# Attention scores from 64-row by 64-column tiles of TensorE, with the queries kept once and no zeros

## The chip, the cores and the metric

The kernel runs as one program on all 8 cores of one Trainium2 chip. The time is the device time of one execution in microseconds, taken from the slowest core. Each core computes 64 of the 512 tokens; no core waits for another, but all of them read the same weights from the chip's memory.

## The reference

One decoder block on x (512 tokens by 1024 channels, float32): a projection, a short gated convolution, a differential attention with 8 heads, two gated output products, a layer norm, a channel mixer that picks single experts out of 16384 by product keys, and a second layer norm. The part that the change touches is the scores of the attention:

```python
# q, k: (batch, 512, 8 heads, 2 components, 64 dims), after a partial rotation
s = jnp.einsum('bqhcd,bkhcd->bhcqk', q_blk, kf) * HEAD_DIM ** -0.5
s = jnp.where(mask, s, -jnp.inf)
p = jax.nn.softmax(s, axis=-1)
a = p[:, :, 0] - lam * p[:, :, 1]
out = jnp.einsum('bhqk,bkhe->bqhe', a, vf)
```

Each head has two components of 64 dimensions, and each component has scores of its own: a score sums over 64 dimensions, not over the 128 that a head has in all.

## The kernel before

Each engine has a program written out by hand, and semaphores tie them together. There is no scheduler: an engine runs its instructions in the order of its method (`tensor`, `scalar`, `vector`, `pool`, `sync`). Weights and x come as 112 panels of 128 by 1024 float32 in pairs of 1 MB, in the order in which TensorE uses them, into a ring of 24 slots. SyncE issues the load of a pair (L165) once TensorE has counted the slots' last users in `ring.used`.

The order on TensorE, in the method `tensor` of `Mixers`, is this:

- `keep_clock` (L468): 9 products of the zeros in `qT`, while the first panels are on their way. They wait for the memset of `qT` on VectorE (L755).
- `key(0)` to `key(3)`, the query block, `key(4)`, `key(5)`. A key is 24 matmuls of 128 by 512 (L454) for one head: both components of all 512 tokens, the head's 128 dimensions on the 128 partitions. The queries are turned (L281, `turn_queries`) before the last 8 matmuls of `key(5)`, and ScalarE copies them out of PSUM into `qT` (L683).
- `score(0)` and `score(1)`, then `own_block("b")` (L184, 128x64 tiles: the two halves of the columns go to the two halves of the partitions), `key(6)`, `turn_probs(0)`, `key(7)`, `turn_probs(1)`, `conv_part(0)` and `conv_part(1)` (L481 with 64 columns of weights, L491 with 32), `score(2)` and `score(3)`, `conv_part(2)` and `conv_part(3)`, `turn_probs(2)`, the gate blocks and so on to the values (L557, L574), the output products (L184) and the first layer norm, whose result is `x1`.

`score(pair)` computes two heads ("parities"), two components each, for the 64 own tokens: four matmuls (L505) with 64 columns of weights and 512 streamed key columns. Component c goes to bank 2 * (pair % 2) + c of the four banks of `scores`, parity p to partitions 64 p to 64 p + 63. The weights are `qT[:, component, j, 64 tokens]` with all 128 partitions: the partitions of the other component hold zeros, so a sum over 128 dimensions gives the 64 that count. That is why `qT` is [128, 2, 4, 128], is cleared by L755 and is filled by two ScalarE copies, one for each half of the partitions. TensorE has two matmul records for each float32 matmul, so that a `score` has 8 records.

VectorE takes the scores (`maxima`, L813), ScalarE the exponentials (L648), VectorE the difference (L829), TensorE turns it (`turn_probs`, L281). `key(6)` waits on the first pair's `scores_read` (L436), as it writes into their bank; `score(2)` waits on `k_ready` 8, the rotated eighth key (L794).

After `x1` comes the second half, the class `Peer`: the queries of the product keys, the top 16 of them on VectorE (L1177 to L1203), and 128 indirect DMAs on GpSimd (L1034) that gather 128 rows of 4 KB each from `u_tab` and `v_tab`. VectorE takes dot products with the rows of `u_tab` (L1218), and TensorE sums those of `v_tab` (L1099).

Of the kernel before, what the change touches and what calls it, by code (L numbers as in the profile page):

```python
# [23 lines left out]
F32 = mybir.dt.float32  # L24
# [3 lines left out]
ACT = mybir.ActivationFunctionType  # L28
# [4 lines left out]
P = 128  # L33
D = 1024
T = 512
OWN = T // CORES
# [6 lines left out]
PAIRS = HEADS // 2  # L43
HD = 64
# [6 lines left out]
HALF_ROT = ROT_DIM // 2  # L51
# [23 lines left out]
KEY_SLOTS = 6  # L75
# [62 lines left out]
def tiles(nc, ctx, *named, side="left"):  # L138
    return [ctx.enter_context(nc.sbuf_tensor(name, shape, dtype, side=side)) for name, shape, dtype in named]
# [151 lines left out]
class Mixers:  # L291
# [9 lines left out]
    def __init__(self, nc, ctx, a, shared):  # L301
# [20 lines left out]
        with ExitStack() as first:  # L322
            (self.mask, self.trig, self.kT, self.k_partner, self.q_rows, self.q_rot, self.qT, self.scores_in, self.a_rows,
             self.stat) = tiles(
                nc, first, ("mask", [P, T], F32), ("trig", [P, 2, self.ANGLES], F32), ("kT", [P, KEY_SLOTS, T], F32),
                ("k_partner", [P, T], F32), ("q_rows", [P, 2 * PAIRS, HD], F32),
                ("q_rot", [P, 4, 2 * PAIRS, HALF_ROT], F32), ("qT", [P, 2, PAIRS, P], F32),
                ("scores_in", [P, 2, 2, T], F32), ("a_rows", [P, 2, T], F32), ("stat", [P, 2, 10], F32), side="right")
        with ExitStack() as second:
            (self.axT, self.conv, self.conv_T, self.gate, self.o_rows, self.subln, self.yT, self.mergedT) = tiles(  # L330
# [80 lines left out]
    def tensor(self, pe):  # L411
        nc, shared = self.nc, self.shared
        ring, proj, turn, scores = shared.ring, shared.proj, shared.turn, shared.scores
# [15 lines left out]
        def key(head, between=None, place=0):  # L429

            name = f"k{head}"
            out = self.key_bank(head)
            if head in (4, 5):
                proj.wait_free(pe, name)
            elif head >= 6:
                pe.wait_ge(self.scores_read, 2)  # L436
            high, low = (by[:, head % 2] for by in (self.wk_hi, self.wk_lo))
            passes = ((high, self.x_hi), (low, self.x_hi), (high, self.x_lo))

            order = [(c, n) for n in (0, 2, 1) for c in range(DT)]  # L440
            if head == 0:
                order.sort(key=lambda cn: (cn[0] // 2 + (cn[1] > 0), cn[1] == 0, cn[1], cn[0]))
            pe.wait_ge(self.wk_hi_taken, head + 1)
            for at, (c, n) in enumerate(order):
                if between and at == place:
                    between()
                if n == 1:
                    pe.wait_ge(self.wk_lo_taken, head + 1)
                if head == 0 and n == 0:
                    pe.wait_ge(self.x_hi_taken, c // 2 + 1)  # L450
                if head == 0 and n == 2:
                    pe.wait_ge(self.x_lo_taken, c // 2 + 1)
                by, x = passes[n]
                last = nc.tensor.matmul(out, by[:, P * c:P * c + P], x[:, c], start=(at == 0), stop=(at == len(order) - 1))  # L454
            last.then_inc(ring.used, 1 + TT if head == 0 else 1)
# [9 lines left out]
        def keep_clock(out, operand, count):  # L465

            for _ in range(count):
                nc.tensor.matmul(out[:, 0:2 * P], operand[:, 0:P], operand, start=True, stop=True)  # L468
# [26 lines left out]
        def score(pair):  # L495

            shared.turn.wait_read(pe, "q")
            pe.wait_ge(self.k_ready, 8 if pair >= 2 else 2 * pair + 2)
            if pair >= 2:
                pe.wait_ge(self.scores_read, 2 * pair - 2)  # L500
            for component in range(2):
                for parity in range(2):
                    head = 2 * pair + parity
                    half, j = head // PAIRS, head % PAIRS
                    last = nc.tensor.matmul(  # L505
                        scores[OWN * parity:OWN * parity + OWN, 2 * (pair % 2) + component],
                        self.qT[:, component, j, OWN * half:OWN * half + OWN], self.kT[:, head % KEY_SLOTS], start=True, stop=True)
            last.then_inc(self.scored, 1)

        def turn_probs(pair):  # L510
# [4 lines left out]
            return self.own[:, c]  # L515

        pe.wait_ge(self.qT_clear, 1)
        keep_clock(turn["q"], self.qT[:, 0, 0:2].rearrange("p a n -> p (a n)"), 9)
        key(0, spread_rows, 6)
        for head in range(1, 4):  # L520
            key(head)
# [2 lines left out]
        key(4)  # L524
        key(5, turn_queries, 2 * DT)
        score(0)
        score(1)
        own_block("b", own_tokens)
        key(6)
# [3 lines left out]
        conv_part(0)  # L533
        conv_part(1)
        score(2)
        score(3)
        conv_part(2)
# [13 lines left out]
        for c in range(DT):  # L551
# [4 lines left out]
            for n, (rows, probs, tile) in enumerate(passes):  # L556
                last = nc.tensor.matmul(scores[:, c % 4], rows[:, tile, P * c:P * c + P], probs[:, tile], start=(n == 0),  # L557
                                        stop=(n == len(passes) - 1))
# [8 lines left out]
        for pair in range(PAIRS):  # L567
            for c in range(DT):
                if pair == 0:
                    pe.wait_ge(self.axT_ready, c + 1)  # L570
                for parity in range(2):
                    head = 2 * pair + parity
                    panel = ring.panel(pe, FIRST[f"v{head}"])
                    last = nc.tensor.matmul(out[OWN * parity:OWN * parity + OWN, P * pair:P * pair + P],  # L574
                                            self.axT[:, c, OWN * head:OWN * head + OWN], panel[:, P * c:P * c + P],
                                            start=(c == 0), stop=(c == DT - 1))
# [48 lines left out]
    def scalar(self, act):  # L625
        nc, shared = self.nc, self.shared
        ring, proj, turn = shared.ring, shared.proj, shared.turn

        def wk_high(head):

            panel = ring.panel(act, FIRST[f"k{head}"])
            if head >= 2:
                act.wait_ge(ring.used, DONE[f"k{head - 2}"])
            nc.scalar.activation(self.wk_hi[:, head % 2], panel, ACT.Copy).then_inc(self.wk_hi_taken, 1)  # L634
# [43 lines left out]
        product_out("q", self.q_rows[:].rearrange("p a n -> p (a n)"), (ring.used, DONE["q"]))  # L678
        bank = shared.wait_turned(act, "q")
        act.wait_ge(self.qT_clear, 1)  # L680
        for component in range(2):
            rows = slice(HD * component, HD * component + HD)
            last = nc.scalar.activation(self.qT[rows, component], bank[rows].rearrange("p (j n) -> p j n", j=PAIRS),  # L683
                                        ACT.Copy)
        last.then_inc(turn.reading("q"), 1)
        wk_high(6)
        act.wait_ge(self.lam_ready, 1)
        nc.scalar.activation(self.lam[:, 2:4], self.lam[:, 0:2], ACT.Exp).then_inc(self.lam_exp, 1)
# [19 lines left out]
        bank = shared.wait_turned(act, "z")  # L708
# [3 lines left out]
        for c in range(DT):  # L712
            act.wait_ge(shared.ax_done, c + 1)
            nc.scalar.activation(self.axT[:, c], shared.scores[:, c % 4], ACT.Copy).then_inc(self.axT_ready, 1)
            if c == 4:

                bank = shared.wait_turned(act, "halo").rearrange("p (j t n) -> p j t n", j=4, t=P // TILE)
# [7 lines left out]
        for part in range(2):  # L725
            bank = shared.wait_turned(act, f"merged{part}")[:, 0:2 * P]
# [653 lines left out]
```

## Time and profile before

| what | us |
|---|---|
| runs of the kernel before | 418.07, 420.11, 442.25 (median 420.11) |
| the profiled execution, its own time | 417.97 |
| its span on the slowest core (core 4), from the first to the last instruction | 416.2 |
| around the span | 1.8 |
| spans of the eight cores | 408.5 to 416.2 |
| PE busy, PE loads busy, DVE busy, ACT busy, POOL busy | 280.7, 173.6, 208.9, 64.7, 175.1 |

The profile shows one execution, on core 4 unless another is named. In a timeline a row gives the start, the busy time, the engine, the line, the operation, what is written and read, the shape, the number of instructions that were merged into the row, and in brackets the idle time before it with what ended it. The end of a matmul is modelled: where matmuls of one kind follow one another, the distance of their starts tells what they cost, and the mean of one does not.

### The profile page before, as it was taken

What the parts mean: (1) busy time and instruction counts of PE and PEld (TensorE: products, weight loads), DVE (VectorE), ACT (ScalarE), POOL (GpSimd) and SP (SyncE); (2) the same over time, 40 slices, a digit from 0 to 9 for tenths busy, and PEclk for the clock granted to TensorE, in tenths of its full rate; (3) what the DMA queues carried; (4) which work ended last, traced back from release to release, by engine and by line L of the source; (5) the groups of instructions that cost most, each with busy time, mean ns of one, the idle gap of its engine ahead of it and who ended that gap; (6) DMA issues with size and microseconds to landing.
All of it is one profiled execution on the core that took longest, in us unless ns stands there. A gap on an engine that the chain in (4) does not pass through costs nothing.

```text
span 416.2 us, 5101 instructions; the slowest of 8 cores (408.5 to 416.2 us)
## 1 busy us (share of the span) xinstructions
PE 280.7 (67%) x1998; PEld 173.6 (42%) x1998; DVE 208.9 (50%) x480; ACT 64.7 (16%) x108; POOL 175.1 (42%) x149
## 2 busy tenths in 40 slices
PE   7999999999999999988414185507730076300673
PEld 5685747878348875365201052404310032100331
DVE  3698996643110321228359973779147710387103
ACT  4333043422212220111114110001100000000000
POOL 4263140450000000003758876677567765666420
PEclk9899999999899999989955586857995579855898
DMA  7999999999999879993999899999999999999981
GB/s 191 308 341 339 335 335 350 339 323 357 303 367 349 304 309 336 349 328 96 337 329 314 236 288 313 345 322 347 316 341 322 320 319 328 305 309 352 322 296 38
DMA packets 29154, 128.57 MB, mean 309 GB/s; under 512 B 4025, under 2 KB 4669, under 8 KB 22218
## 3 DMA queue, kind: packets, MB, share of 16 engines
q0 software_dynamic: 18592, 67.14, 49.7%
q1 hardware_dynamic: 10240, 60.90, 43.0%
q8 instruction: 16, 0.26, 0.2%
q10 hardware_dynamic: 298, 0.20, 0.2%
q14 instruction: 8, 0.07, 0.0%
HBM read 127.96 MB, written 0.26 MB: 308 GB/s over the span
## 4 chain that ended last, share of the span: by engine, by line
PE 48%; DMA 22%; issue 11%; DVE 10%; POOL 5%; another core or an unknown queue 2%; ACT 0%; POOLq 0%; DVEq 0%; SPq 0%
DMA ring<-in_v_tab,expert 15%; PE proj L184 13%; PE scores L454 8%; DMA ring<-in_u_tab,expert 6%; PE scores L1099 6%; PE scores L557 5%; POOL ring L1034 5%; DVE ring L1218 4%; PE proj L481 4%; PE proj L454 3%; PE turn L491 2%; PE scores L505 2%; PE proj L574 2%; DMA ring<-in_panels 2%
## 5 line engine op out<-in xcount | busy, mean ns | idle before, releaser
L1099 PE MATMUL scores<-ring,diagonal 128*64 128x256 f32 x512 | 77.5, 432 | 108.5 <-DVE diagonal L1229 87.4
L1034 POOL DMA_INDIRECT ring<-in_u_tab,expert x64 | 65.8, 1028 | 134.2 <-DVE expert L1203 103.5
L1218 DVE SCALAR_TENSOR_TENSOR ring<-ring,x_both 128x1024 f32<-128x1024 f32 x64 | 77.2, 1225 | 65.1 <-DMA ring<-in_u_tab,expert 38.9
L1099 PEld LDWEIGHTS scores<-ring,diagonal 128*64 128x64 f32 x512 | 40.9, 153 | 146.2 <-DVE diagonal L1229 74.4
L1034 POOL DMA_INDIRECT ring<-in_v_tab,expert x64 | 74.9, 1171 | 36.6 <-issue 21.4
L400 POOL TENSOR_TENSOR wk_lo<-ring,wk_hi 128x1024 fp32r<-128x1024 f32 x8 | 20.8, 2604 | 35.0 <-ACT wk_hi L634 35.0
L184 PE MATMUL proj<-ring,own 128*64 128x512 f32 x128 | 30.0, 622 | 0.0
L1145 ACT ACTIVATE weight<-dots 128x16 f32<-128x16 f32 x4 | 0.9, 216 | 131.4 <-DVE ring L1218 131.4
L408 POOL TENSOR_TENSOR rows_lo<-ring,rows_hi 128x1024 fp32r<-128x1024 f32 x4 | 10.4, 2647 | 18.4 <-ACT rows_hi L660 18.4
L184 PEld LDWEIGHTS proj<-ring,own 128*64 128x64 f32 x128 | 9.3, 143 | 18.6 <-issue 18.6
L481 PE MATMUL proj<-ring,own 128*64 128x128 f32 x256 | 15.1, 274 | 0.0
L184 PE MATMUL proj<-ring,x1T 128*64 128x256 f32 x128 | 14.5, 380 | 0.5 <-issue 0.5
L481 PEld LDWEIGHTS proj<-ring,own 128*64 128x64 f32 x256 | 14.1, 137 | 1.3 <-issue 1.3
L454 PE MATMUL scores<-x_hi,wk_hi 128*128 128x512 f32 x48 | 13.4, 412 | 0.3 <-ACT x_hi L667 0.3
L454 PE MATMUL scores<-x_hi,wk_lo 128*128 128x512 f32 x48 | 13.2, 408 | 0.5 <-POOL wk_lo L400 0.5
L454 PE MATMUL scores<-x_lo,wk_hi 128*128 128x512 f32 x48 | 12.9, 402 | 0.4 <-DVE x_lo L764 0.4
L1244 DVE SCALAR_TENSOR_TENSOR x<-x,scores 128x256 f32<-128x256 f32 x2 | 0.8, 421 | 23.4 <-PE scores L1099 23.4
L1066 PE MATMUL scores<-sub_keys,pqT 128*64 128x128 f32 x32 | 3.6, 360 | 12.9 <-ACT pqT L1122 10.2
L794 DVE TENSOR_TENSOR kT<-kT,k_partner 128x512 f32<-128x512 f32 x8 | 11.8, 1476 | 0.3
L184 PEld LDWEIGHTS proj<-ring,x1T 128*64 128x64 f32 x128 | 9.4, 137 | 4.7 <-issue 0.9
L900 DVE TENSOR_TENSOR conv<-zT,conv_w 128x512 f32<-128x512 f32 x2 | 1.4, 692 | 19.6 <-ACT zT L718 19.6
L454 PEld LDWEIGHTS scores<-x_hi,wk_lo 128*128 128x128 f32 x48 | 9.5, 199 | 2.9 <-POOL wk_lo L400 0.9
(224 smaller groups left out, 406.2 us busy)
## 6 DMA issues: line engine op xcount, KB each, us to landing
ring<-in_panels SPq DMA_DIRECT2D x53, 1024.0 KB, 19.6
ring<-in_panels SPq DMA_DIRECT2D x6, 512.0 KB, 9.9
sub_keys<-in_sub_keys_columns SPq DMA_DIRECT2D x1, 1024.0 KB, 5.2
ring<-in_u_tab,expert POOLq DMA_INDIRECT x64
ring<-in_v_tab,expert POOLq DMA_INDIRECT x64
own<-in_own_columns SPq DMA_DIRECT2D x1, 256.0 KB, 16.3
mask<-in_mask SPq DMA_DIRECT2D x1, 256.0 KB, 24.4
x<-in_own_rows SPq DMA_DIRECT2D x1, 256.0 KB, 21.0
```

The lines of the kernel that those rows point to most:

```text
L184: last = self.nc.tensor.matmul(out[OWN * half:OWN * half + OWN], left(c), panel[:, HALF * half + columns.start:HALF * half + columns.stop] ...
L400: self.nc.gpsimd.tensor_tensor(self.wk_lo[:, head % 2], ring.panel(pool, FIRST[f"k{head}"]), self.wk_hi[:, head % 2].bitcast(F32), ALU.sub ...
L408: self.nc.gpsimd.tensor_tensor(self.rows_lo[:, n], ring.panel(pool, FIRST["x_rows"] + n), self.rows_hi[:, n].bitcast(F32), ALU.subtract).t ...
L454: last = nc.tensor.matmul(out, by[:, P * c:P * c + P], x[:, c], start=(at == 0), stop=(at == len(order) - 1))
L481: nc.tensor.matmul(out[OWN * parity:OWN * parity + OWN, at], self.own[:, k], panel[:, P * k:P * k + P], start=(k == 0), stop=(k == DT - 1))
L491: last = nc.tensor.matmul(halo[TILE * tile:TILE * tile + TILE, at], self.halo_tile[:, k], panel[:, P * k:P * k + P], start=(k == 0), stop= ...
L505: last = nc.tensor.matmul(scores[OWN * parity:OWN * parity + OWN, 2 * (pair % 2) + component], self.qT[:, component, j, OWN * half:OWN * h ...
L557: last = nc.tensor.matmul(scores[:, c % 4], rows[:, tile, P * c:P * c + P], probs[:, tile], start=(n == 0), stop=(n == len(passes) - 1))
L794: v_.tensor_tensor(self.kT[:, slot], self.kT[:, slot], self.k_partner[:], ALU.add).then_inc(self.k_ready, 1)
L1034: self.nc.gpsimd.indirect_dma_start(self.shared.ring.rows[:, self.slot(n)], None, self.a[("u_tab", "v_tab")[table]][0], bass.IndirectOffse ...
L1099: last = nc.tensor.matmul(self.sums[part][OWN * half:OWN * half + OWN], self.diagonal[:, fold % 2, k], rows[:, first:first + HALF // 2], s ...
L1218: v_.scalar_tensor_tensor(rows, rows, 1.0, self.x1_both[:], ALU.mult, ALU.mult, accum_out=self.dots[:, fold, k:k + 1]).then_inc(self.dotte ...
```

## The change

A score's matmul takes only the 64 partitions of its component, as weights and as streamed data. The tile of the array is then 64 rows by 64 columns: rows by the component, columns by the parity. The queries are kept once, `qT` is [128, 4, 128], one ScalarE copy of 128 partitions fills it in place of two of 64, and the memset that clears it (it now serves `keep_clock` alone) is half as large. Order and number of the instructions on TensorE, VectorE and GpSimd stay as they were; ScalarE has one instruction less. No semaphore is added or dropped. In the changed kernel L505 is L506.

```diff
-                ("q_rot", [P, 4, 2 * PAIRS, HALF_ROT], F32), ("qT", [P, 2, PAIRS, P], F32),
+                ("q_rot", [P, 4, 2 * PAIRS, HALF_ROT], F32), ("qT", [P, PAIRS, P], F32),
...
                     half, j = head // PAIRS, head % PAIRS
+                    dims = slice(HD * component, HD * component + HD)
                     last = nc.tensor.matmul(
                         scores[OWN * parity:OWN * parity + OWN, 2 * (pair % 2) + component],
-                        self.qT[:, component, j, OWN * half:OWN * half + OWN], self.kT[:, head % KEY_SLOTS], start=True, stop=True)
+                        self.qT[dims, j, OWN * half:OWN * half + OWN], self.kT[dims, head % KEY_SLOTS], start=True, stop=True)
...
         pe.wait_ge(self.qT_clear, 1)
-        keep_clock(turn["q"], self.qT[:, 0, 0:2].rearrange("p a n -> p (a n)"), 9)
+        keep_clock(turn["q"], self.qT[:, 0:2].rearrange("p a n -> p (a n)"), 9)
...
         act.wait_ge(self.qT_clear, 1)
-        for component in range(2):
-            rows = slice(HD * component, HD * component + HD)
-            last = nc.scalar.activation(self.qT[rows, component], bank[rows].rearrange("p (j n) -> p j n", j=PAIRS),
-                                        ACT.Copy)
-        last.then_inc(turn.reading("q"), 1)
+        nc.scalar.activation(self.qT[:], bank.rearrange("p (j n) -> p j n", j=PAIRS), ACT.Copy).then_inc(turn.reading("q"), 1)
```

## Rows read from the trace of the kernel before

**Rows 1.** The page: span, and the span in 40 slices.
```profile
span 416.2 us, 5101 instructions; the slowest of 8 cores (408.5 to 416.2 us)
PE   7999999999999999988414185507730076300673
DMA  7999999999999879993999899999999999999981
```
**Rows 2.** The chain of waits, core 4: start, us, what.
```profile
54.31 3.58 PE scores L505 x16
57.89 6.87 PE proj L184 x32
...
87.83 3.58 PE scores L505 x16
```
**Rows 3.** Windows, core 4: stretch, then busy us (count) by engine, clock, DMA share, GB/s.
```profile
145.00:150.00 5.00, 5.00 (x91) 4.96 (x92) 0.00 (x0) 0.60 (x1) 0.00 (x0) 1.00 0.65 238
...
188.50:195.00 6.50, 6.50 (x61) 4.33 (x61) 6.16 (x36) 1.47 (x3) 1.99 (x2) 1.00 0.13 26
195.00:408.00 213.00, 88.61 (x578) 46.70 (x576) 111.88 (x281) 15.02 (x29) 138.72 (x126) 0.73 0.97 315
```
**Rows 4.** Timeline of the weight loads in the second pair of scores.
```profile
87.76 0.20 PEld L505 LDWEIGHTS scores<-kT,qT 128*64 128x64 f32 x4 [0.20 <-issue]
88.24 0.14 PEld L505 LDWEIGHTS scores<-kT,qT 128*64 128x64 f32 x2 [0.29 <-issue]
88.67 0.14 PEld L505 LDWEIGHTS scores<-kT,qT 128*64 128x64 f32 x2 [0.29 <-issue]
89.10 0.14 PEld L505 LDWEIGHTS scores<-kT,qT 128*64 128x64 f32 x2 [0.28 <-issue]
```
**Rows 5.** Timeline of TensorE from the scores to the turns of the probabilities.
```profile
54.24 3.65 PE L505 MATMUL scores<-kT,qT 128*64 128x512 f32 x16
57.72 7.04 PE L184 MATMUL proj<-ring,own 128*64 128x512 f32 x32
64.69 2.11 PE L454 MATMUL scores<-x_hi,wk_hi 128*128 128x512 f32 x8
...
70.27 0.60 PE L281 MATMUL turn<-identity,a_rows 128*128 128x128 f32 x4
...
87.76 3.65 PE L505 MATMUL scores<-kT,qT 128*64 128x512 f32 x16
91.24 3.66 PE L481 MATMUL proj<-ring,own 128*64 128x128 f32 x64
94.84 1.95 PE L491 MATMUL turn<-ring,halo_tile 128*32 128x128 f32 x64
96.72 3.97 PE L481 MATMUL proj<-ring,own 128*64 128x128 f32 x64
...
102.50 0.65 PE L281 MATMUL turn<-identity,a_rows 128*128 128x128 f32 x4
```
**Rows 6.** Timeline of the other engines around the scores.
```profile
52.51 1.20 ACT L683 ACTIVATE qT<-turn 64x512 f32<-64x512 f32 x2 [9.30 <-PE turn L281]
62.28 0.08 DVE L813 DVE_READ_ACCUMULATOR2_ANT stat<- 128x1 f32 x1
65.07 0.75 DVE L829 SCALAR_TENSOR_TENSOR a_rows<-scores_in,stat,a_rows 128x512 f32<-128x512 f32 x1
81.49 2.78 DVE L794 TENSOR_TENSOR kT<-kT,k_partner 128x512 f32<-128x512 f32 x1
95.48 0.75 DVE L829 SCALAR_TENSOR_TENSOR a_rows<-scores_in,stat,a_rows 128x512 f32<-128x512 f32 x1
```
**Rows 7.** The loads of the panels, L165: issues, then issue to landing.
```profile
L165 SPq DMA_DIRECT2D ring<-in_panels x53: 327/328/5957, 4.5 to 167.3; - x53
DMA to landing us min/median/max: 8.7/19.6/29.9
```
**Rows 8.** Timeline, the start on core 4.
```profile
1.03 0.91 DVE L755 MEMSET qT<- 128x1024 f32 x1 [1.03 <-PEq L1369]
2.00 6.52 PE L468 MATMUL turn<-qT 128*128 128x256 f32 x18 [2.00 <-DVE qT L755]
```
**Rows 9.** Timeline, the first scores on core 1.
```profile
58.54 3.65 PE L505 MATMUL scores<-kT,qT 128*64 128x512 f32 x16
```
**Rows 10.** The cores' spans and mean granted clocks.
```profile
core 1: 414.7 us, clock 0.832
...
core 4: 416.2 us, clock 0.844
```
**Rows 11.** Windows of core 4, then of core 1, as in rows 3.
```profile
8.50:23.00 14.50, 13.34 (x47) 9.38 (x47) 10.42 (x11) 5.49 (x6) 4.88 (x3) 0.88 0.97 297
...
8.50:23.00 14.50, 11.92 (x26) 7.40 (x27) 11.01 (x12) 5.71 (x6) 4.80 (x2) 0.65 1.01 316
```

## The prediction

> **What bounds the kernel now.** I read the page's slices first [rows 1]. Each slice is 10.4 us. TensorE is busy to nine tenths or more from the second to the seventeenth slice, up to some 177 us; from the nineteenth on it is mostly half idle, while the DMA engines are busy all along. So there are two halves: one with both TensorE and DMA full, and one with DMA alone. Which of the two bounds the first half is not to be read off the slices, so the chain of waits came next. It lists both groups of scores as its own pieces, 3.58 us each, with the blocks behind them joined on [rows 2]: TensorE's work, one instruction after another, sets the time there. The third view is the DMA's windows [rows 3]. Between 145 and 150 us the DMA engines are at 0.65, between 188.5 and 195 at 0.13, and from 195 to 408 at 0.97 and 315 GB/s. The second half is a stream of gathered rows that starts when the first expert numbers are known, and ends when its bytes are through. The first of those gathers hangs on x1, and x1 hangs on TensorE. A microsecond off TensorE's chain is thus a microsecond off the start of a stream of fixed length, and the end should move by as much.
>
> **The scores themselves.** In the second group of scores the weight loads come in twos, at 88.24, 88.67, 89.10: a round every 0.43 us with two loads, after a first entry that holds four [rows 4]. There are 16 matmul records in a group and 3.48 us from its start to that of the next block (87.76 to 91.24, and 54.24 to 57.72) [rows 5], so 8 rounds of 0.43 us (3.44) with two matmuls beside one another, the two column halves. That more than two tiles can run together is seen in the convolution: L481, with two column tiles, takes 3.60 us for 64 records (91.24 to 94.84), and L491, with four, 1.88 us for 64 (94.84 to 96.72), both with 128 streamed columns [rows 5]. Four tiles side by side halve the time of two.
>
> The trace of before has no product whose rows are split, so what the row halves do is bounded from both sides. Best case: the four tiles of a `score` (component by parity) run side by side as the four of L491 do. The 32 records of all scores then need 8 rounds in place of 16, and 8 × 0.43 = 3.44 us go. Worst case: none of the four runs beside another, 32 rounds in place of 16, 16 × 0.43 = 6.9 us more. In the middle: the row halves take turns and the column halves stay as they are, nothing gained. I take the best case. L491 is the nearest row, and nothing that the two components would have to share is left: each has its own partitions of `kT` and `qT`, and its own bank of `scores`.
>
> The Trainium skill (TensorEngine Tiling, "Gotcha 1: PSUM Pressure") says that row tiles may not write into the same PSUM bank at once. By that rule a component in the bank of the other would wait, and the sum would be the middle case, no gain. The code puts the components into different banks, so it does not bite; no run here shows it yet.
>
> **What the change adds on TensorE** is two more changes of tile shape. Before, the scores have the shape of the block behind them (128x64), now they have not. A change of shape shows in L481: 32 rounds at a quarter of the 0.43 us are 3.44 us, and 3.60 us pass until L491 [rows 5], some 0.15 us for the change. Entering the scores is a change in both kernels. Leaving them is new, twice: 2 × 0.15 = 0.3 us. From below it is nothing, from above a wait for the last matmul to come out, no more than one round, 0.43 us each, 0.9 in all.
>
> The Trainium skill (TensorEngine Tiling, "Key Properties") has it that a change of tiling mode drains TensorE. The row agrees as far as there is a gap, and with 0.15 us it is small; by a full round each, an estimate by that rule, the sum would be -2.6 us in place of -3.1.
>
> **ScalarE and VectorE.** The two copies into `qT` take 1.20 us from 52.51, and end at 53.71; `score(0)` starts at 54.24 [rows 5, 6]. One copy of 128 partitions takes 0.60 (half of the row for two, since both have 512 elements a partition), and ends at 53.1. It stands beside the last 8 matmuls of `key(5)`, so nothing comes of it on the chain. ScalarE goes on to the high part of `key(6)`'s weights 0.5 us earlier, which has until `key(6)` at 64.69. The memset falls from 0.91 to some 0.46 us [rows 8], and `keep_clock` starts 0.45 us earlier; the first key waits for its panel anyhow. Nothing is gained, and the rival below has what it may cost.
>
> **What is late next.** Each wait of TensorE behind the scores has to hold when TensorE comes 1.6 us earlier (4 rounds less 0.15) after the first group and 3.1 us earlier after the second:
> - `key(6)` waits for the first pair's scores to be read, at 62.36 (62.28 + 0.08) [rows 6]. It starts at 64.69 [rows 5]; 1.6 earlier is 63.1. 0.7 us of room is left. VectorE does not get there earlier for the scores' sake, as it is turning keys until then. This is the tightest.
> - `turn_probs(0)` needs the difference, ready at 65.82 [rows 6], and comes at 70.27 - 1.6 = 68.7.
> - `score(2)` needs the eighth key, ready at 84.27 [rows 6]. That key hangs on TensorE and so moves along by 1.6, to 82.7, and the scores to 86.2. The distance stays 3.5 us.
> - `turn_probs(2)` comes at 102.50, and the last difference is ready at 96.23 [rows 5, 6]. Now it comes at 99.4, and the difference is ready earlier too, as the scores are.
> - Panels. The loads are issued when TensorE frees slots and land 8.7 to 29.9 us later, the last issued at 167.3 [rows 7]. The stream then falls to 0.13 from 188.5 on [rows 3], and the last panels are used after that, in the queries of the last folds. The DMA engines have slack of 0.35 × 5 = 1.75 us at 145 to 150 and some 5.6 us (0.87 × 6.5) at 188.5 to 195 [rows 3]. 3.1 us come out of that 7.4. The stream can follow.
>
> **Sum:** -3.44 + 0.3 = -3.1 us on TensorE's chain, all of it passed on. Against the profiled execution's own time: 417.97 - 3.1 = 414.9 us (span 413.1). That execution is the fastest of four. The other two near it took 418.07 and 420.11; the median of the runs shown is 420.11 with one far above it. The mean of the three near one another is 418.7, so I put the forecast at 418.7 - 3.1 = 415.6 us. That is 0.7%: less than the 2% that a measurement of this kernel can tell from no change.
>
> **Rivals.**
> 1. *The row halves take turns.* For it: no row of before shows them together. Against it: L491's four tiles. It gives no rounds less and 0.3 us more, 418.7 + 0.3 = 419.0 us. Chance 0.13. Its far end, every tile by itself, is 418.7 + 6.9 = 425.6 us.
> 2. *The transfers hide it.* TensorE gets ahead, the panels or the gathers do not, and a wait for panels takes the place of the scores. For it: DMA at 0.97 or more in nearly every stretch, and cores whose x1 is later that don't end later (core 1 starts its scores at 58.54, 4.3 us after core 4, and its span is 414.7 against 416.2 us [rows 9, 10]). Against it: the slack counted above. Time 418.7, chance 0.13.
> 3. *The clock, the slower side.* Place: the gap between `keep_clock` and the first key, where TensorE now stops 0.45 us sooner. Core 4's granted clock averages 0.88 from 8.5 to 23 us, core 1's 0.65 [rows 11], and core 1's scores start at 58.54 against 54.24 [rows 5, 9]. So a longer stretch at the lower of the two levels (1.2 in place of 2.4 GHz) costs 4.3 us. If the shorter cover turned core 4 and its like into core 1, the sum would be -3.1 + 4.3 = +1.2 us, 419.9. It decides from 3.1 us lost, three quarters of core 1's lag. Against it: the same product work with the same start gave 0.88 and 0.65 on two cores of one run, so the level there is more a matter of luck than of 0.45 us. Chance 0.08.
>
> **How the numbers follow.** The forecast has 0.66, the rivals 0.13, 0.13 and 0.08. The forecast's own range is 415.6 with -3.4 and -2.6 for the unknown costs (415.3 to 416.1), plus what three executions differ by, about 1.2 on either side: 414.0 to 417.3. The range for 8 in 10 reaches below that by what a lucky run of the clock gives, and above into rivals 1 to 3 as far as 419.9: 411.8 to 420.0. Faster by over 2% would need 8 us, for which there is no mechanism, only scatter: 0.04. Slower by over 2% needs rival 1's far end and more: 0.03. Within 2%: 0.93.
>
> **What would show each step right or wrong.** Right: weight loads at the scores' line in fours every 0.43 us; from a group's start to the next block's about 1.9 us in place of 3.48; the first matmul of `key(6)` without a wait for VectorE; the first gathers 3 us earlier on each core, other things alike, with the DMA share at 145 to 150 us up. Wrong: loads still in twos (rival 1); TensorE waiting for panels after 105 us, or the stretch from the first gather to the end longer by what was won (rival 2); a clock below 0.88 between 8.5 and 23 us on the slowest core (rival 3). If `key(6)` shows an idle time ended by L813, the room of 0.7 us was misread.

## The result, and the profile after

The changed kernel takes 417.65 us in the median of 22 runs, the kernel before 419.88 us. The ratio is 0.9959, with a 95% interval from 0.9942 to 0.9977: faster by 0.4%, or 1.7 us, where 3.1 us were forecast. The medians are of all runs, while the ratio leaves out those in which a die's cores had a lower clock and the time was some per cent longer.

The page of the profiled execution of the changed kernel (its own time 416.51 us), with the slices of TensorE and of the DMA:

```profile
span 414.7 us, 5100 instructions; the slowest of 8 cores (409.4 to 414.7 us)
PE   6999999998999999999405097307640077500773
DMA  8999999999999969992999999999999999999981
q8 instruction: 16, 0.26, 0.2%
```

The picture is that of [rows 1]: TensorE is full for the first 180 us, the DMA engines until the end. The last line is a queue that the prediction did not look at. It carries TensorE's own code: 16 packets, 0.26 MB, 16 KB each. That it is TensorE's is seen in an experiment below (`wide_after`): with 768 TensorE instructions less there are 13 packets, three less, so that a packet holds 256 instructions.

The scores did what was asked of them. This is the timeline of the weight loads at the first group, core 4, to be held against [rows 4]:

```profile
57.46 0.21 PEld L506 LDWEIGHTS scores<-kT,qT 64*64 64x64 f32 x8 [0.36 <-issue]
57.95 0.15 PEld L506 LDWEIGHTS scores<-kT,qT 64*64 64x64 f32 x4 [0.28 <-issue]
58.37 0.15 PEld L506 LDWEIGHTS scores<-kT,qT 64*64 64x64 f32 x4 [0.28 <-issue]
```

Four loads come every 0.43 us, where two came before: the four tiles run side by side. The timeline of TensorE, as [rows 5]:

```profile
57.46 1.95 PE L506 MATMUL scores<-kT,qT 64*64 64x512 f32 x16
59.34 7.09 PE L184 MATMUL proj<-ring,own 128*64 128x512 f32 x32
66.36 2.11 PE L454 MATMUL scores<-x_hi,wk_hi 128*128 128x512 f32 x8
...
89.48 1.95 PE L506 MATMUL scores<-kT,qT 64*64 64x512 f32 x16
91.36 1.30 PE L481 MATMUL proj<-ring,own 128*64 128x128 f32 x19
93.65 2.72 PE L481 MATMUL proj<-ring,own 128*64 128x128 f32 x45 [0.98 <-issue]
96.30 1.95 PE L491 MATMUL turn<-ring,halo_tile 128*32 128x128 f32 x64
98.19 1.30 PE L481 MATMUL proj<-ring,own 128*64 128x128 f32 x19
100.66 2.73 PE L481 MATMUL proj<-ring,own 128*64 128x128 f32 x45 [1.17 <-issue]
103.32 1.95 PE L491 MATMUL turn<-ring,halo_tile 128*32 128x128 f32 x64
105.20 0.66 PE L281 MATMUL turn<-identity,a_rows 128*128 128x128 f32 x4
```

A group takes 1.88 us from its start to that of the next block (57.46 to 59.34, 89.48 to 91.36) in place of 3.48: 1.60 us less, twice, as forecast. But within L481 there are idle times that [rows 5] do not have: 0.98 us in the third part of the convolution and 1.17 us in the fourth, each behind the 19th record. "issue" says that the profile shows nothing that TensorE waited for. From the start of the second scores to the turn of the probabilities it is 15.72 us (89.48 to 105.20); before, it was 14.74 (87.76 to 102.50). The second group saved 1.60 us, and the stretch around it became longer on this core.

The same idle time was there before the change, small, and on core 4 hardly to be seen: L481 at 96.72 takes 3.97 us in [rows 5] where its twin at 91.24 takes 3.66. On core 5 of the same execution it is plain. Timeline of the kernel before, core 5:

```profile
99.90 1.30 PE L481 MATMUL proj<-ring,own 128*64 128x128 f32 x19
102.52 2.73 PE L481 MATMUL proj<-ring,own 128*64 128x128 f32 x45 [1.32 <-issue]
```

The table has stretches of TensorE's timeline for nine kernels, one profiled execution each, as means over the eight cores in us; "idle" is TensorE's idle time within the convolution products, from the first L481 to the turn of the third pair's probabilities, and part of the column to its left. The last column but one is a ratio worked out from the first two stretches (their sum against the 48.83 us of before, over 420 us), to stand beside the measured ratio. `shift_code` was run once and has no ratio.

| kernel | first scores to first L481 | first L481 to the turn | idle | first gather to the end | ratio by the first two | ratio measured |
|---|---|---|---|---|---|---|
| before | 22.46 | 26.37 | 0.47 | 219.2 | 1 | 1 |
| changed | 20.91 | 26.16 | 1.48 | 221.8 | 0.9958 | 0.9959 |
| first_pairs | 20.91 | 26.46 | 0.61 | 219.6 | 0.9965 | 0.997 |
| last_pairs | 22.46 | 26.96 | 2.12 | 220.0 | 1.0014 | 0.9991 |
| wide_before | 22.47 | 25.19 | 0.00 | 219.2 | 0.9972 | 0.9986 |
| wide_after | 20.91 | 23.63 | 0.00 | 219.5 | 0.9898 | 0.9894 |
| shift_code | 20.91 | 26.43 | 1.74 | 221.5 | | |
| scores_twice | 25.89 | 25.55 | 0.00 | 222.5 | 1.0062 | 1.012 |
| shallow_queue | 20.91 | 25.72 | 1.24 | 220.1 | 0.9948 | 0.9947 |

The second row holds the answer: the first group's 1.55 us are kept, and of the second group's 1.60 us only 0.2 are left. The measured ratios have intervals of 0.002 to 0.004 on either side. The ratio by the stretches lies within them in every row but that of `scores_twice`.

### The profile page after: what moved, and what is told of

Read it like the earlier page. It is cut to its first block, busy times and chain, and to the rows that moved or that the text cites. A ratio compares the mean times of both kernels' runs of the same rounds, so it can differ in the third digit from the quotient of the medians.

```text
span 414.7 us, 5100 instructions; the slowest of 8 cores (409.4 to 414.7 us)
## 1 busy us (share of the span) xinstructions
PE 281.4 (68%) x1998; PEld 172.2 (42%) x1998; DVE 208.9 (50%) x480; ACT 63.9 (15%) x107; POOL 171.6 (41%) x149
## 4 chain that ended last, share of the span: by engine, by line
PE 46%; DMA 27%; DVE 12%; issue 10%; POOL 3%; ACT 0%; another core or an unknown queue 0%; DVEq 0%; SPq 0%; POOLq 0%
DMA ring<-in_v_tab,expert 20%; PE proj L184 13%; PE scores L454 9%; DMA ring<-in_u_tab,expert 6%; PE scores L558 5%; DVE ring L1215 4%; PE scores L1096 4%; PE proj L481 4%; POOL ring L1031 3%; PE proj L454 3%; PE turn L491 2%; PE proj L575 2%; DMA ring<-in_panels 2%; PE turn L281 1%; PE scores L468 1%
## 5 line engine op out<-in xcount | busy, mean ns | idle before, releaser
L1096 PE MATMUL scores<-ring,diagonal 128*64 128x256 f32 x512 | 80.8, 449 | 102.9 <-DVE diagonal L1226 83.1
L1031 POOL DMA_INDIRECT ring<-in_u_tab,expert x64 | 64.9, 1014 | 133.8 <-DVE expert L1200 102.9
L1096 PEld LDWEIGHTS scores<-ring,diagonal 128*64 128x64 f32 x512 | 40.0, 159 | 144.8 <-DVE diagonal L1226 71.0
L1031 POOL DMA_INDIRECT ring<-in_v_tab,expert x64 | 73.3, 1145 | 36.2 <-issue 20.8
L400 POOL TENSOR_TENSOR wk_lo<-ring,wk_hi 128x1024 fp32r<-128x1024 f32 x8 | 19.9, 2490 | 38.5 <-ACT wk_hi L635 38.5
L184 PE MATMUL proj<-ring,own 128*64 128x512 f32 x128 | 28.3, 595 | 0.0
L481 PE MATMUL proj<-ring,own 128*64 128x128 f32 x256 | 15.5, 275 | 2.2 <-issue 2.2
L481 PEld LDWEIGHTS proj<-ring,own 128*64 128x64 f32 x256 | 14.0, 137 | 4.1 <-issue 4.0
L454 PE MATMUL scores<-x_lo,wk_hi 128*128 128x512 f32 x48 | 13.8, 422 | 0.3 <-DVE x_lo L761 0.3
L454 PEld LDWEIGHTS scores<-x_hi,wk_hi 128*128 128x128 f32 x48 | 9.5, 205 | 5.9 <-issue 3.2
## 6 DMA issues: line engine op xcount, KB each, us to landing
ring<-in_panels SPq DMA_DIRECT2D x53, 1024.0 KB, 17.4
```

The lines of the kernel that those rows point to most:

```text
L184: last = self.nc.tensor.matmul(out[OWN * half:OWN * half + OWN], left(c), panel[:, HALF * half + columns.start:HALF * half + columns.stop] ...
L400: self.nc.gpsimd.tensor_tensor(self.wk_lo[:, head % 2], ring.panel(pool, FIRST[f"k{head}"]), self.wk_hi[:, head % 2].bitcast(F32), ALU.sub ...
L481: nc.tensor.matmul(out[OWN * parity:OWN * parity + OWN, at], self.own[:, k], panel[:, P * k:P * k + P], start=(k == 0), stop=(k == DT - 1))
L1031: self.nc.gpsimd.indirect_dma_start(self.shared.ring.rows[:, self.slot(n)], None, self.a[("u_tab", "v_tab")[table]][0], bass.IndirectOffse ...
L1096: last = nc.tensor.matmul(self.sums[part][OWN * half:OWN * half + OWN], self.diagonal[:, fold % 2, k], rows[:, first:first + HALF // 2], s ...
```

## The experiments

Theory A: TensorE runs out of code in the convolution products. A part of the convolution (`conv_part`) has 256 TensorE instructions (64 loads and 64 matmul records in L481, as many in L491). It takes 5.5 us of work, and the code comes in packets of 256 instructions. Theory B, the rival of the prediction: the transfers hide half of the gain.

**One group at a time.** `first_pairs` and `last_pairs` are the kernel before (queries twice, with zeros), with the smaller tiles for two pairs only:

```diff
+                    dims = slice(HD * component, HD * component + HD) if pair in (0, 1) else slice(0, P)
...
-                        self.qT[:, component, j, OWN * half:OWN * half + OWN], self.kT[:, head % KEY_SLOTS], start=True, stop=True)
+                        self.qT[dims, component, j, OWN * half:OWN * half + OWN], self.kT[dims, head % KEY_SLOTS], start=True, stop=True)
```

> The tiles of 64 rows for pairs 0 and 1 alone (the queries kept twice with zeros, as before; pairs 2 and 3 with 128 rows). Theory A, instruction supply: the stretch with the convolution products (from the first L481 to the turn of the third pair's probabilities) is held by the fetch of TensorE's instructions, so that what is saved before it is kept and what is saved within it is given back. Expected: first scores to convolution 20.9 us as after (22.5 before), convolution to the turn 26.4 us as before and as after, time like that of the changed kernel, 0.996 of before. Theory B, the transfers hide half of TensorE's gain: half of the edit gives half of the gain, 0.998.

Measured: 0.997 (0.9943 to 0.9998). The first stretch has its 20.91 us, the second is at 26.46, with 0.61 us idle.

> The tiles of 64 rows for pairs 2 and 3 alone. Theory A: the scores take 1.9 us in place of 3.5, the idle time of TensorE within the convolution products grows from a mean of 0.5 us over the cores to 1.5 or more, the stretch from the first L481 to the turn of the third pair's probabilities stays at 26.2 to 26.4 us, and the time is that of before within noise, 0.999 to 1.001. Theory B: no idle time there, 24.8 us for the stretch, time 0.998.

Measured: 0.9991 (0.9961 to 1.002). The scores take 1.88 us, and the stretch takes 26.96 us, with 2.12 us idle. That is longer than before, and longer than the 26.2 to 26.4 expected. Timeline of core 4:

```profile
87.47 1.95 PE L506 MATMUL scores<-kT,qT 64*64 64x512 f32 x16
...
94.92 1.31 PE L481 MATMUL proj<-ring,own 128*64 128x128 f32 x19
97.12 2.73 PE L481 MATMUL proj<-ring,own 128*64 128x128 f32 x45 [0.90 <-issue]
```

The two ratios alone do not tell theory B's 0.998 from either; the stretches do. The first edit is worth its 1.55 us, the second one nothing.

**Fewer instructions for the same products.** `wide_after` is the changed kernel with the panels of h and c cut as those of the other blocks are (128 rows of the weight by its 1024 columns), so that a matmul streams 512 columns. The columns in all, the weights and the ring are as before; a part has 64 TensorE instructions in place of 256. `wide_before` is the kernel before with the same edit.

```diff
-            for k in range(DT):
+            for k in (2 * part, 2 * part + 1):
                 for out, name in ((h, "h"), (c, "c")):
-                    for parity in range(2):
-                        panel = ring.panel(pe, FIRST[f"{name}{2 * part + parity}"])
-                        nc.tensor.matmul(out[OWN * parity:OWN * parity + OWN, at], self.own[:, k],
-                                         panel[:, P * k:P * k + P], start=(k == 0), stop=(k == DT - 1))
+                    panel = ring.panel(pe, FIRST[f"{name}{k}"])
+                    for side in range(2):
+                        nc.tensor.matmul(out[OWN * side:OWN * side + OWN], self.own[:, k],
+                                         panel[:, HALF * side:HALF * side + HALF], start=(k == 0), stop=(k == DT - 1))
```

The halo products (L491) and the two copies into `zT` follow suit, and so does the layout of the panels in memory.

> The changed kernel with the same convolution products in a quarter of the instructions: the panels of h and c cut by rows of the weight, so that each product streams 512 columns in place of 128 (64 TensorE instructions a part in place of 256, the same columns in all). Theory A: the idle times within the convolution products go, the stretch from the first of them to the turn of the third pair's probabilities takes 24.0 to 24.4 us in place of 26.2, and TensorE comes to the second half 5.0 us earlier than in the kernel before (3.2 of the scores, 0.5 of idle time that before had, the rest from fewer pauses); time 0.988 to 0.992. Theory B: stretch shorter too, but the time stays at 0.996, as the transfers set it.

Measured: 0.9894 (0.9867 to 0.9922). Its page, and the timeline of core 4:

```profile
span 413.1 us, 4332 instructions; the slowest of 8 cores (399.8 to 413.1 us)
q8 instruction: 13, 0.21, 0.2%
```

```profile
87.25 1.95 PE L505 MATMUL scores<-kT,qT 64*64 64x512 f32 x16
89.13 3.65 PE L480 MATMUL proj<-ring,own 128*64 128x512 f32 x16
92.71 1.92 PE L490 MATMUL turn<-ring,halo_tile 128*32 128x512 f32 x16
94.56 3.65 PE L480 MATMUL proj<-ring,own 128*64 128x512 f32 x16
98.15 1.92 PE L490 MATMUL turn<-ring,halo_tile 128*32 128x512 f32 x16
100.00 0.66 PE L281 MATMUL turn<-identity,a_rows 128*128 128x128 f32 x4
```

There is no idle time left on any core, and from the second scores to the turn it is 12.75 us (87.25 to 100.00) in place of 15.72. The stretch came out at 23.63 us, a little below what was expected. The two stretches together are 4.3 us shorter than before, where 5.0 were expected.

> The kernel before with the convolution products in a quarter of the instructions. Theory A: the stretch from the first of them to the turn of the third pair's probabilities takes 25.7 to 26.0 us, 0.5 less than before, and the change of the tiles is worth its full 3.2 us between this kernel and wide_after (0.75%). Time 0.997 to 0.999. Theory B: the two wide kernels differ by half of that or less.

Measured: 0.9986 (0.9951 to 1.0021), stretch 25.19 us (25.7 to 26.0 expected), no idle time. Between the two wide kernels lie 1.56 us in the first stretch and 1.56 in the second: 3.12 us, the whole of the forecast. Their ratios are 0.9 percentage points apart, with intervals that do not meet, and theory B would have had 0.4 or less. With the supply of code out of the way, the change is worth what the prediction had.

**Where the idle time sits.** `shift_code` adds four tiny products, 16 TensorE instructions, in front:

```diff
+        for _ in range(4):
+            nc.tensor.matmul(turn["q"][:, 0:2], self.qT[:, 0], self.qT[:, 0, 0:2], start=True, stop=True)
         key(0, spread_rows, 6)
```

> The changed kernel with four tiny products (2 streamed columns) behind keep_clock, 16 more TensorE instructions (8 weight loads, 8 matmul records) ahead of the rest. Theory A, instruction supply: TensorE's idle times within the convolution products come where a block of 256 instructions ends, so they move forward by 8 records: from behind the 19th record of L481 in the third and fourth part to behind the 11th, on every core that has them. Theory C, a semaphore (panels landed, scores read) ends them: they stay behind the 19th record.

Measured: 422.14 us, one run. Timeline of core 4:

```profile
89.85 0.87 PE L481 MATMUL proj<-ring,own 128*64 128x128 f32 x11
91.11 3.16 PE L481 MATMUL proj<-ring,own 128*64 128x128 f32 x53 [0.40 <-issue]
94.20 1.96 PE L491 MATMUL turn<-ring,halo_tile 128*32 128x128 f32 x64
96.09 0.87 PE L481 MATMUL proj<-ring,own 128*64 128x128 f32 x11
98.40 3.16 PE L481 MATMUL proj<-ring,own 128*64 128x128 f32 x53 [1.45 <-issue]
```

The idle times moved from behind the 19th record to behind the 11th, 8 records earlier for 8 records more in front, on every core that has them. A semaphore would have kept its place in the program. It is the place in the code that counts. The two places are 128 matmul records and 128 loads apart, 256 instructions, the content of one packet. A part has as many, but the distance is not that of the parts: cores 1, 2 and 6 of the kernel before and core 2 of the changed one have an earlier idle time behind the 36th record of L481 in the second part. From there to the 19th of the third part are 28 + 64 + 16 + 19 = 127 records, those of the scores among them.

**Why the code is late.** The packets of q8 in the traces, from 70 to 112 us, start a median of 7.2 us apart in the kernel before and in the changed one (80 in 100 between 6.5 and 8.0), while a part's work is 5.5 us. That TensorE waits for them is seen in the times: these two profiles have 16 idle times over 0.15 us in L481, and each of them ends 2.3 to 2.5 us after a packet starts. The distance is no fixed pace of the supply: in wide_after the packets are 24 us apart, as the code is used more slowly. But where the changed kernel idles in the fourth part, on seven cores, the packet that ends it comes 7.0 to 8.1 us after the one before. So a part with 5.5 us of work runs dry, unless something with few instructions stands ahead of it and lets the code get ahead. The scores are just that, 32 instructions in 3.48 us; now they are 1.88 us, and most of the rest is waited. The Trainium skill (Runtime: NRT & Kernel Launch, "Instruction fetch mechanics") has blocks of 16 KB, 256 instructions, that the sequencer fetches ahead by itself, with the crossing of a block mostly hidden. The size agrees with the runs here; that it is hidden does not, where 256 instructions take 5.5 us and the DMA engines are full.

`shallow_queue` asks whether the code stands behind queued panels. SyncE holds back each pair until the one three ahead of it has landed:

```diff
+        landed = pair - 3
+        if 2 * landed >= EARLY:
+            slot, loads = 2 * landed % SLOTS, landed // PAIR_SLOTS + 1
+            sp.wait_ge(self.loaded[slot // 2], 16 * (loads - 1 if slot < EARLY else loads))
```

> The changed kernel with at most three pairs of panels under way: SyncE issues a pair only when the one three ahead of it has landed. This asks whether the fetches of TensorE's code are slow because they stand behind queued panels. If they do: from 70 to 112 us they come less than 6 us apart instead of 7.2, the idle times within the convolution products fall from a mean of 1.5 us to below 0.5, and the time falls by 0.2%. If the load on the DMA engines as such slows them, whatever is queued: 7.2 us apart as before, idle times of 1.5 us.

Measured: 0.9947 (0.9918 to 0.9976), packets of code 6.9 us apart, idle time 1.24 us. The edit did thin the queue: on core 4 a pair lands a median of 9.8 us after its issue, where it was 17.4 in the changed kernel. The code came hardly sooner, so this is nearly the second case: what is queued matters little. That the load on the DMA engines as such makes the fetches slow fits, but is only argued; no run here has that stretch with the engines idle.

**Does TensorE's time reach the end?** `scores_twice` is the kernel before with `for component in (0, 1, 0, 1)` in the scores of pairs 0 and 1.

> The kernel before, with the scores of pairs 0 and 1 computed twice over (8 more matmuls, 3.43 us of TensorE, ahead of the stretch with the idle times). Theory A: TensorE's time there is passed on whole, 1.008 of before, and the stretch from the first gather to the end stays at a mean of 219 to 220 us. Theory B, the transfers hide half: 1.004.

Measured: 1.012 (1.0076 to 1.0164). The first stretch grew by 3.43 us. The second shrank by 0.82, as no core has any idle time there; that had not been expected. The 32 added instructions move the ends of the blocks by 16 records, but `shift_code` moved them too and kept the idle time, so why it is gone is open. The time rose by 5.0 us, where 2.6 are left in the two stretches (the interval begins at 3.2), so nothing speaks for theory B, which has a part of it hidden. The account by the stretches misses here all the same: in this execution the stretch from the first gather to the end is 222.5 us, 3 us longer than in the kernel before; why is open.

**On another chip.** These three ran on a chip on which every kernel is slower, the kernel before too (427.42 us).

> The changed kernel again, as it stands, on the chip and beside the runs that wide_again has. Theory A: 0.996 of before, idle times of 1.5 us (mean over the cores) within the convolution products, 219 to 222 us from the first gather to the end.

Measured: 0.9979 (0.9951 to 1.0008), which by itself does not tell the change from none; 1.62 us idle, and 219.6 us from the first gather to the end.

> The kernel wide_after again. Theory A: 0.990 of before, no idle time within the convolution products, 2.5 us less than after_again. Theory B (the transfers set the end): no more than 1 us less than after_again.

Measured: 0.9928 (0.9902 to 0.9954), less than expected, with no idle time, and 0.5 percentage points (2.2 us) below after_again, where 2.5 us were expected.

`scores_between` has `score(2)` and `score(3)` between the third and the fourth part:

```diff
         conv_part(1)
+        conv_part(2)
         score(2)
         score(3)
-        conv_part(2)
         conv_part(3)
```

> The changed kernel with the scores of pairs 2 and 3 between the third and the fourth convolution part, not between the second and the third. Theory A: the fetches of code stay some 7 us apart and set the length of the stretch, so it stays at 25.8 to 26.8 us; the idle time shows behind other records, 1.2 to 2.2 us in all, and the time stays at 0.996. If it is the place of the scores that makes the idle time (a wait on their results, or on panels), it goes: stretch 24.7 us, 0.992.

Measured: 0.9972 (0.9947 to 0.9998), stretch 26.24 us (26.36 in after_again), 1.73 us idle, now also behind the 36th record of the third part, where the 32 instructions of the scores no longer stand ahead. Moving the scores moves the idle time and leaves its sum.

## Why the prediction was wrong

- **What bounds the kernel.** Right in its two halves. The stretch from the first gather to the end is 219.2 to 220.1 us in six of the nine kernels, whatever they do ahead of it, and the difference of TensorE's stretches gives the measured ratios of the changed kernel and of wide_after within their intervals. But "a microsecond off TensorE's chain" was taken as the same thing everywhere. It is so only where TensorE has its code.
- **The scores.** Right in mechanism and size: the tiles of the row halves run side by side, 1.72 us for the four rounds of a group, and 0.16 us for the change of shape behind it, where 0.15 had been put. The Trainium skill (TensorEngine Tiling, "Key Properties") has TensorE drained at such a change. A full round for it, the prediction's estimate, would have been 0.43; the row has 0.16. No run put two components into one bank, so the rule on banks stays untried.
- **What is late next** is the step that failed, in its entry on `turn_probs(2)`: "Now it comes at 99.4". It went through semaphores and panels and left out the instructions themselves. Of the second group's 1.60 us, 1.4 were lost, and 1.0 of them went into more idle time at the ends of code blocks (0.0 to 2.6 us from core to core). Another 0.2 is core 3 alone, and not the idle time itself: its granted clock is at the lower level for 3.4 us from 99.4 us on, and the 45 records behind the idle time take 1.6 us longer there than in the part before. Whether the idle time brought that on is open; core 3 of `wide_after` has such a fall of the clock at 99.5 us without one. Timeline of core 3, changed kernel:

```profile
91.37 2.73 PE L481 MATMUL proj<-ring,own 128*64 128x128 f32 x45 [0.38 <-issue]
...
99.48 4.33 PE L481 MATMUL proj<-ring,own 128*64 128x128 f32 x45 [2.27 <-issue]
```

  The last 0.2 are pauses too short to be shown as idle. The sum of -3.1 us becomes 1.55 + 0.2 = 1.76 us, and 1.7 were measured. How much would be given back could not be read from the trace of before, but the sign was there: the 3.97 us of L481 in [rows 5] beside 3.66 were shown and not asked about.
- **The room of 0.7 us at `key(6)`** was enough. VectorE has read the first pair's scores in the changed kernel at 64.85, and `key(6)` starts at 66.36 without an idle time, so that 1.5 us of room are left where the prediction had 0.7:

```profile
64.77 0.08 DVE L810 DVE_READ_ACCUMULATOR2_ANT stat<- 128x1 f32 x1
```

- **The rivals.** The row halves do not take turns. That the transfers hide a part is not borne out: on no core does TensorE wait for a panel between 60 and 190 us. Their share at 145 to 150 us went up as forecast, from a mean of 0.65 over the cores to 0.86, and the slack was enough. But the other sign of this rival is there in the changed kernel's profile. Its first gathers start a mean of 3.5 us earlier (190.3 us against 193.8), more than the 1.76 us of the two stretches, and the stretch from there to the end is 221.8 us in place of 219.2. The same kernel has 219.6 in `after_again`, and the two wide kernels, 3.1 us apart in TensorE's stretches, have 219.2 and 219.5, so this goes with the execution and not with the change. What makes it so is open.
- **The clock** of the first 23 us is a matter of luck. Core 4, the slowest, shows the sign of the third rival, and it decides nothing: it has a granted clock of 0.65 there in the changed kernel and its first scores 3.2 us later (57.46 against 54.24), yet its span is 1.5 us shorter. Over all eight cores the clock of that stretch is a mean of 0.84, where it was 0.82, and the first scores start at a mean of 55.35 us in place of 55.94.
- **The range** held the time, though not the forecast's own range, 414.0 to 417.3. The size was off by nearly a factor of two, as half of the sum rested on the stretch that gives back. That the median, 417.65 us, is 2.1 us above the forecast is only in part this: the base was put at 418.7 us, and 419.88 were measured.

## What to carry to other kernels

Before you price a saving on the busiest engine, count its instructions a microsecond in the stretch behind it: where TensorE goes through a 16 KB block of code faster than the next one comes (here 5.5 us against 7.0 to 8.1), time saved ahead of it can be given back. It need not be, as `scores_twice` has the same parts without idle time. Small idle times marked "issue", at places 256 instructions apart, are the sign, and they show on some cores first, so look at all of them. The remedy is fewer, wider instructions, as in wide_after: 512 streamed columns in place of 128 took another 0.7% off the changed kernel's time (0.5% on the other chip), and let the change have its full worth.

## What the runs showed of the hardware

- Four tiles of 64 rows by 64 columns in float32, with 512 streamed columns, run side by side at full speed: a round of four every 0.43 us, like a round of two tiles of 128 by 64.
- TensorE's code comes in packets of 16 KB, 256 instructions. In a dense stretch with the DMA engines full they were a median of 7.2 us apart; TensorE stood still for up to 2.3 us at the end of a block, and went on 2.3 to 2.5 us after the packet's start.
- Chips differ. On the one of the last three experiments the kernel before took 427.42 us. This window of core 5 there has a granted clock of 0.84, in a stretch where the changed kernel's core 4 had 1.00 on the chip of its own profile:

```profile
60.00:80.00 20.00, 20.00 (x87) 10.40 (x87) 12.11 (x28) 7.52 (x14) 5.18 (x2) 0.84 1.00 343
```
